# Modulation rows by TensorE, an earlier scaling of x, and a staggered second block

### Which function is being tuned?

```python
c_act = jax.nn.silu(c)
mod = (c_act @ w_ada[l] + b_ada[l])[:, None, :]          # w_ada: 1024 x 6144
shift1, scale1, gate1, shift2, scale2, gate2 = jnp.split(mod, 6, axis=-1)
h = modulate(rmsnorm(x, norm1_w[l]), shift1, scale1)     # h * (1 + scale) + shift, 1024 x 1024
proj = h @ w_in[l]
...
dn_qkv = jax.nn.silu(causal_dwconv(dn_qkv, dn_conv_w[l]))
...
x = x + gate1 * (merged @ w_out[l])
```

### What was edited?

TensorE now sums the scale and the shift itself: c, repeated over 32 columns, is the stationary operand, a quarter (256 columns) of each piece is streamed, and the four quarters go to four column groups of the array and so to four groups of 32 partitions. The row that results is copied by VectorE and turned into columns by two transposes. VectorE no longer sums groups 1 and 0; it normalises all eight tiles of x before the shift is added. ScalarE scales all eight tiles before it splits the first weights, and splits the second block's weights after the first eighth of h. GpSimd copies the taps ahead of its subtraction. The second block's products run two eighths behind the first's. The other three groups are summed as before.

```diff
--- before.py
+++ after.py
@@ -98,6 +98,7 @@
     LATER = (6, 4, 4, 4, 4, 2, 0, 0, 0)
     GROUPS = (1, 0, 2, 3, 4)
     A_SLOTS = KD
+    EARLY_N, FIRST_LAG = 3, 2
     x_high = g.early
 
     xT = lambda k: g.x_k[:, k] if k < PAIRS else x_high[:, k - PAIRS]
@@ -111,10 +112,17 @@
     stage = g.sbk[:, 2:4]
     raw, ld, w_hi, w_lo = g.raw, g.ld, g.w_hi, g.w_lo
     ps = [ph.ps(f"s{i}", [P, S]) for i in range(2)]
+
+
+    ROWS, QUARTER = 2, D // 4
+    row_sb = acc[:, 0, 0:ROWS * QUARTER].rearrange("p (j n) -> p j n", j=ROWS)
     ps_ss, ps_mod = ph.ps("ss", [P, S]), ph.ps("mod", [P, 5 * KD])
+    ps_row = ph.ps("row", [P, ROWS, QUARTER])
+    ps_turn = ps[0][:, 0:ROWS * QUARTER].rearrange("p (j n) -> p j n", j=ROWS)
     ld_small, ld_c, ld_x, ld_a = ph.sem("ld_small"), ph.sem("ld_c"), ph.sems("ld_x", KD), ph.sems("ld_a", A_SLOTS)
     ld_ones, ld_const, ld_mask = ph.sem("ld_ones"), ph.sem("ld_const"), ph.sem("ld_mask")
     st = ph.sems("st", 2)
+    row_done, row_copied, turned = (ph.sem(n) for n in ("row_done", "row_copied", "turned"))
     c_done, acc_done, eps_set = (ph.sem(n) for n in ("c_done", "acc_done", "eps_set"))
     sq_done, sum_done, ss_done, std_done, rtok_done = (ph.sem(n) for n in ("sq_done", "sum_done", "ss_done", "std_done", "rtok_done"))
     diag_done, spread_done, rstd_done, mask_done = (ph.sem(n) for n in ("diag_done", "spread_done", "rstd_done", "mask_done"))
@@ -139,8 +147,10 @@
         def load_a(j, k):
 
             no = j * KD + k
-            if no >= A_SLOTS:
-                sp.wait_ge(acc_done, no - A_SLOTS + 1)
+            if ROWS * KD > no - A_SLOTS >= 0:
+                sp.wait_ge(row_done, no - A_SLOTS + 1)
+            elif no >= A_SLOTS:
+                sp.wait_ge(acc_done, no - A_SLOTS - ROWS * KD + 1)
             sp.dma_start(wa[:, no % A_SLOTS], d["w_ada"][GROUPS[j], k // 4][:, k % 4]).then_inc(ld_a[no % A_SLOTS], 16)
 
         sp.dma_start(c_in[:], d["c"]).then_inc(ld_c, 16)
@@ -223,11 +233,10 @@
         for k in range(KD):
             act.wait_ge(xn_done, k + 1)
             act.activation(xT(k), xT(k), ACT.Copy, scale=g.mod[:, KD + k:KD + k + 1]).then_inc(xs_done, 1)
-            if k == KD - 3:
-                split(0)
-            if k == KD - 2:
+        split(0)
+        for k in range(KD):
+            if k == 1:
                 split(1)
-        for k in range(KD):
             act.wait_ge(hf_done, k + 1)
             act.activation(g.h_hi[:, k], hf[:, k % 2], ACT.Copy).then_inc(hh_done, 1)
             act.activation(g.h_own[:, k], hf[:, k % 2, T0:S], ACT.Copy).then_inc(own_done, 1)
@@ -248,11 +257,10 @@
         def low(n):
             s = n % 2
             pool.wait_ge(hi_done, n + 1)
-            ins = pool.tensor_tensor(w_lo[:, s], raw[:, s, 0:KD * P].rearrange("p (k m) -> p k m", k=KD),
-                                     as_f32(w_hi[:, s]), ALU.subtract)
             if n < N:
-                ins = pool.tensor_copy(taps[:, n], raw[:, s, KD * P:BLK])
-            ins.then_inc(lo_done, 1)
+                pool.tensor_copy(taps[:, n], raw[:, s, KD * P:BLK])
+            pool.tensor_tensor(w_lo[:, s], raw[:, s, 0:KD * P].rearrange("p (k m) -> p k m", k=KD),
+                               as_f32(w_hi[:, s]), ALU.subtract).then_inc(lo_done, 1)
 
         pool.memset(g.eps[:], EPS).then_inc(eps_set, 1)
         for n in range(N + 1):
@@ -266,11 +274,11 @@
             dst, c_k, piece = acc[:, j % 2], g.c_act[:, k:k + 1], wa[:, no % A_SLOTS]
             dve.wait_ge(ld_a[no % A_SLOTS], 16 * (no // A_SLOTS + 1))
             if k == 0:
-                if j >= 2:
-                    dve.wait_ge(mod_done, j - 1)
+                if j >= ROWS + 2:
+                    dve.wait_ge(mod_done, j - ROWS - 1)
                 ins = dve.tensor_scalar(dst, piece, c_k, None, ALU.mult)
             else:
-                dve.wait_ge(acc_done, no)
+                dve.wait_ge(acc_done, no - ROWS * KD)
                 ins = dve.scalar_tensor_tensor(dst, piece, c_k, dst, ALU.mult, ALU.add)
             ins.then_inc(acc_done, 1)
 
@@ -304,32 +312,38 @@
             if k >= 2:
                 dve.wait_ge(sum_done, k - 1)
             dve.tensor_tensor(rstd[:], rstd[:] if k >= 2 else sq[:, 0], sq[:, k % 2], ALU.add).then_inc(sum_done, 1)
-        dve.wait_ge(c_done, 1)
-        for k in range(KD):
-            if k == 4:
-                dve.wait_ge(std_done, 1)
-                dve.reciprocal(rstd_tok[:], std_tok[:]).then_inc(rtok_done, 1)
-                dve.wait_ge(rtok_done, 1)
-                dve.tensor_tensor(hf[:, 0].rearrange("p (t n) -> p t n", t=TILES),
-                                  g.const[:, C_IDENT:C_IDENT + P].unsqueeze(1).to_broadcast([P, TILES, P]),
-                                  rstd_tok[:].unsqueeze(2).to_broadcast([P, TILES, P]), ALU.mult).then_inc(diag_done, 1)
-            condition(0, k)
-        normalise(0)
-        normalise(1)
+        dve.wait_ge(std_done, 1)
+        dve.reciprocal(rstd_tok[:], std_tok[:]).then_inc(rtok_done, 1)
+        dve.wait_ge(rtok_done, 1)
+        dve.tensor_tensor(hf[:, 0].rearrange("p (t n) -> p t n", t=TILES),
+                          g.const[:, C_IDENT:C_IDENT + P].unsqueeze(1).to_broadcast([P, TILES, P]),
+                          rstd_tok[:].unsqueeze(2).to_broadcast([P, TILES, P]), ALU.mult).then_inc(diag_done, 1)
+
+        def row(j):
+            dve.wait_ge(row_done, KD * (j + 1))
+            dve.tensor_copy(row_sb[:, j], ps_row[:, j]).then_inc(row_copied, 1)
+
+        def add_bias(j):
+
+            dve.wait_ge(turned, j + 1)
+            at = slice(GROUPS[j] * KD, (GROUPS[j] + 1) * KD)
+            by_block = "p (q h) -> p q h"
+            cols = ps_turn[:, j].rearrange("p (h q x) -> p q h x", h=2, q=4)[:, :, :, 0]
+            dve.tensor_tensor(g.mod[:, at].rearrange(by_block, h=2), cols,
+                              g.small["b_ada"][:, at].rearrange(by_block, h=2), ALU.add).then_inc(step, 1)
+
+        for k in range(EARLY_N):
+            normalise(k)
+        row(0)
         dve.wait_ge(ld_small, 16 * 4)
-        dve.wait_ge(mod_done, 1)
-        dve.tensor_tensor(g.mod[:, KD:2 * KD], ps_mod[:, KD:2 * KD], g.small["b_ada"][:, KD:2 * KD], ALU.add).then_inc(step, 1)
+        add_bias(0)
         dve.wait_ge(step, 1)
         dve.scalar_tensor_tensor(g.mod[:, KD:2 * KD], g.mod[:, KD:2 * KD], 1.0, g.small["norms"][:, 0:KD],
                                  ALU.add, ALU.mult).then_inc(step, 1)
-        for k in range(KD):
-            condition(1, k)
-            if k < 4:
-                normalise(k + 2)
-        normalise(KD - 2)
-        normalise(KD - 1)
-        dve.wait_ge(mod_done, 2)
-        dve.tensor_tensor(g.mod[:, 0:KD], ps_mod[:, 0:KD], g.small["b_ada"][:, 0:KD], ALU.add).then_inc(step, 1)
+        for k in range(EARLY_N, KD):
+            normalise(k)
+        row(1)
+        add_bias(1)
         dve.wait_ge(step, 3)
         dve.wait_ge(mask_done, 1)
         masked(0)
@@ -344,7 +358,7 @@
             convolve(n)
             for _ in range(LATER[n]):
                 condition(*next(later))
-        dve.wait_ge(mod_done, 5)
+        dve.wait_ge(mod_done, len(GROUPS) - ROWS)
         dve.tensor_tensor(g.mod[:, 2 * KD:5 * KD], ps_mod[:, 2 * KD:5 * KD], g.small["b_ada"][:, 2 * KD:5 * KD], ALU.add)\
            .then_inc(step, 1)
         dve.wait_ge(step, 4)
@@ -357,14 +371,18 @@
 
         def product(*blocks):
 
-            for n in blocks:
-                pe.wait_ge(lo_done, n + 1)
-                if n >= 2:
-                    pe.wait_ge(out_done, n - 1)
-            for k in range(KD):
-                if 0 in blocks:
-                    pe.wait_ge(hl_done, k + 1)
+            if blocks[0] >= 2:
+                pe.wait_ge(lo_done, blocks[0] + 1)
+                pe.wait_ge(out_done, blocks[0] - 1)
+            for step_k in range(KD + FIRST_LAG * (len(blocks) - 1)):
                 for n in blocks:
+                    k = step_k - FIRST_LAG * (n - blocks[0])
+                    if not 0 <= k < KD:
+                        continue
+                    if n < 2 and k == 0:
+                        pe.wait_ge(lo_done, n + 1)
+                    if n == 0:
+                        pe.wait_ge(hl_done, k + 1)
                     s, first = n % 2, cols_of(n).start
                     for i, (w, x) in enumerate(three(w_hi[:, s, k], w_lo[:, s, k], g.h_hi[:, k], g.h_lo[:, k])):
                         for c0 in range(0, S, HALF):
@@ -375,8 +393,27 @@
                     if k == KD - 1:
                         mm.then_inc(mm_done, 1)
 
+        def rows(j, ks):
+
+            for k in ks:
+                no = j * KD + k
+                pe.wait_ge(ld_a[no % A_SLOTS], 16 * (no // A_SLOTS + 1))
+                c_k = g.c_act[:, k:k + 1].to_broadcast([P, P // 4])
+                for q in range(4):
+                    mm = pe.matmul(ps_row[q * 32:(q + 1) * 32, j], c_k, wa[:, no % A_SLOTS, q * QUARTER:(q + 1) * QUARTER],
```

(21 more changed lines are left out.)

### What did one profiled run look like?

How to read it: one execution, slowest core, us unless ns; L and a number is a source line. 1 busy time by engine, 2 the same in 40 slices (tenths; PEclk the granted TensorE clock), 3 DMA queues, 4 the chain that set the end, 5 groups by cost and what they waited for, 6 DMA issues and landing times. The chain is left out here.

```text
span 799.9 us, 13268 instructions; the slowest of 8 cores (782.2 to 799.9 us)
## 1 busy us (share of the span) xinstructions
PE 679.4 (85%) x5439; PEld 570.3 (71%) x5439; DVE 391.5 (49%) x637; ACT 257.3 (32%) x462; POOL 119.3 (15%) x81
## 2 busy tenths in 40 slices
PE   0618898988899958897998999986899979999994
PEld 0317687966666747776886998774468978999994
DVE  3799667337633799981000233233464355444201
ACT  4244322354434424444120222263342022333101
POOL 0021223244133131120221000001531000000000
PEclk9858998789899979998999999999589997999998
DMA  8992773112935876575911898953600999988500
GB/s 263 298 333 100 226 233 119 53 50 77 234 73 129 220 244 171 152 197 167 259 58 39 261 331 226 325 188 99 221 1 6 264 290 338 300 291 266 178 2 27
DMA packets 76734, 146.17 MB, mean 183 GB/s; under 512 B 23105, under 2 KB 42753, under 8 KB 76546
## 3 DMA queue, kind: packets, MB, share of 16 engines
q1 hardware_dynamic: 76674, 145.33, 59.8%
HBM read 123.74 MB, written 21.04 MB: 181 GB/s over the span
## 5 line engine op out<-in xcount | busy, mean ns | idle before, releaser
L1077 PE MATMUL prep_ps_s<-h_hi,h_w_hi 128*128 128x512 f32 x256 | 108.7, 425 | 19.3 <-ACT prep_stage L768 16.4
L1077 PE MATMUL prep_ps_s<-h_lo,h_w_hi 128*128 128x512 f32 x256 | 103.9, 406 | 0.0
L1077 PE MATMUL prep_ps_s<-h_hi,h_w_lo 128*128 128x512 f32 x256 | 103.6, 405 | 0.0
L1077 PEld LDWEIGHTS prep_ps_s<-h_hi,h_w_hi 128*128 128x128 f32 x256 | 49.7, 194 | 36.3 <-issue 14.3
L1941 PE MATMUL tail_ps_b<-tail_h,weights_ring 128*128 128x130 f32 x544 | 63.2, 280 | 0.0
L1941 PEld LDWEIGHTS tail_ps_b<-tail_h,weights_ring 128*128 128x128 f32 x544 | 63.1, 196 | 0.0
L868 POOL TENSOR_TENSOR h_w_lo<-h_raw,h_w_hi 128x1024 fp32r<-128x1024 f32 x15 | 35.9, 2392 | 158.4 <-ACT h_w_hi L749 158.4
L1077 PEld LDWEIGHTS prep_ps_s<-h_hi,h_w_lo 128*128 128x128 f32 x256 | 49.8, 194 | 12.2
L1077 PEld LDWEIGHTS prep_ps_s<-h_lo,h_w_hi 128*128 128x128 f32 x256 | 49.8, 194 | 10.4
L1904 DVE SCALAR_TENSOR_TENSOR tail_u<-tail_ps_b,tail_taps,tail_u 128x128 f32<-128x128 f32 x88 | 30.9, 351 | 42.4 <-ACT tail_u L1848 40.8
L274 DVE SCALAR_TENSOR_TENSOR pa_acc<-table,c_act,pa_acc 128x1024 f32<-128x1024 f32 x35 | 46.8, 1337 | 3.8 <-DMA table<-w_ada_dram 1.4
(11 more groups left out here) (265 smaller groups left out, 1221.8 us busy)
## 6 DMA issues: line engine op xcount, KB each, us to landing
weights_ring<-w_tail_dram SPq DMA_DIRECT2D x79, 512.0 KB, 10.7
table<-w_ada_dram SPq DMA_DIRECT2D x48, 512.0 KB, 14.1
early<-w_tail_dram SPq DMA_DIRECT2D x29, 512.0 KB, 10.6
h_raw<-w_in_dram SPq DMA_DIRECT2D x25, 514.0 KB, 5.7
proj_dram<-prep_stage SPq DMA_DIRECT2D x32, 256.0 KB, 3.3
tables_dram<-table SPq DMA_DIRECT2D x32, 256.0 KB, 5.0
table<-tables_dram SPq DMA_DIRECT2D x16, 512.0 KB, 10.0
table<-proj_dram SPq DMA_DIRECT2D x12, 512.0 KB, 5.4
```

The source lines that it names most:

```text
L1077: mm = pe.matmul(ps[half][:], w, h, start=q == 0 and i == 0, stop=q == KD - 1 and i == 2)
```

### How fast was the old version?

| | us |
|---|---|
| median of 3 runs | 797.9 (797.42 to 799.44) |
| the profiled execution, device time | 801.16 |
| its span, slowest core | 799.9 |
| spans of the eight cores | 782.2 to 799.9 |
| TensorE busy | 679.4 (85%) |
| VectorE busy | 391.5 (49%) |
| ScalarE busy | 257.3 (32%) |
| GpSimd busy | 119.3 (15%) |
| granted TensorE clock, mean on that core | 0.917 |

### Did it help?

The kernel now needs 1.0% less time.

The changed kernel takes 790.99 us (median of 4 runs; its undisturbed runs lie between 790.36 and 791.39) against 798.67 us for the kernel before in the same comparison: a ratio of 0.9898, 95% interval 0.9867 to 0.9929, so about 8 us faster. The profiled execution took 790.36 us, with spans of 775.5 to 789.0 us on the eight cores (before: 782.2 to 799.9).

A forecast was written before the change was run, and what follows sets the result against it. VectorE's chain of shift sums and held-back normalisations was taken to bound the first product. Gains of 3 + 1.3 + 1 = 5.3 us, against perhaps 0.5 us of later loads, gave 793.0 us, range 787.8 to 797.6.

The forecast's parts named there:

- largest term: Start of the products: with 16 sums taken from VectorE, the first eighth reaches TensorE about 3 us earlier.
- three gains: Earlier first products 3 us, smaller hole before block 2 1.3 us, higher clock at the first products 1 us.
- TensorE can take the sums because four column groups run together: TensorE's sums: products into different column groups overlap, so a 256-column piece takes about 0.6 us, 1.2 at 0.50 clock.
- The rival: TensorE's sums: column groups run one after another, 3.8 us a piece, shift near 90 us, kernel about 822; slower 0.08.
- The start of the products: Ahead of the first product: row ends near 53, copy and turn at 55, first eighth near 59, about 3 us earlier.
- TensorE's queue ahead of the shift: Before the shift's row: TensorE first ends its mask rows, perhaps at 44 us, so the row ends near 53.
- the last arrival: Ahead of the shift: its last piece arrives by 50.5 us at the latest, when VectorE began the last sum.
- the 6 that I gave: From row to first product: row near 53, copy and turn at 55, first eighth at TensorE near 59 us.
- GpSimd's first subtraction: Before the first product: ready by 56 us and no longer waiting behind the second block's.
- The stagger: Before block 2: block 0 ends 2.8 us ahead of block 1, so some 1.3 of the 3.22 us hole go.
- The clock of the first products: At the first products: a TensorE that was busy before may find the clock up, saving 1 us.
- passing it on: After the first products: TensorE is busy behind the gain and should pass it on to the kernel's end.

The follow-up runs named there:

- second profile: The whole change, unedited, timed again against the kernel before: 807.77 us beside 818.22, ratio 0.9903.

### Why was the prediction right, and which of its terms were off?

The prediction was 793.0 us in a range of 787.8 to 797.6, with faster at 0.84. The measured 791.0 us, a ratio of 0.9898, lies in it. The mechanism of its largest term held. Of the three gains that were added up one was too small, one of about the right size and one did not come, and a gain that had no term came beside them; that the sum ended as near as it did is in part luck.

**The main cause.** The running sums of the shift on VectorE set when the products could start. TensorE has taken them over, so the shift, and with it h, now waits only for the last piece of the shift's weights to land. In the kernel before VectorE worked on the shift's sums and two normalisations until 57.5 us and the first product started at 62.2 us; after, VectorE is idle for 7.97 us ahead of the shift, the row is complete 1.1 us after its last piece could be used, and the first product starts at 55.2 us (medians of the eight cores). With TensorE's rows and VectorE's new order alone, and neither the stagger nor the new order of ScalarE and GpSimd, the first product started at 56.9 us and the kernel was faster by a ratio of 0.9950 (interval 0.9928 to 0.9973), about half of the whole gain. It is not the order of VectorE's work by itself: with the sums left on VectorE and all the normalising done first, the first product started at 66.1 us and the kernel was slower (1.0044, interval 1.0013 to 1.0075).

**TensorE can take the sums because four column groups run together: right.** The forecast took the overlap from eight instructions of a later stage and reckoned 0.6 us for a piece, and 1.2 us at the low clock. Measured: 1.08 us at the low clock, 0.83 us each in the first four pieces (3.31 us together) and 0.64 us in later ones at the high clock. The rival, four groups one after another and 3.8 us for a piece, did not come. The Trainium skill, on the page "TensorE: Matmul & The Clock Gate", in the part on packing small matmuls by row and column tiling, says that matmuls whose outputs stand in different groups of 32 partitions run at the same time; this trace agrees: four products of 256 columns into four such groups took 1.08 us together, where two of 512 columns, also 1024 in all, took 3.78 us at the same low clock.

**The start of the products: right in kind, too small.** I gave 3 us; it came 7.0 us earlier in the median core and 5.1 us in the slowest. The step that was mis-sized is TensorE's queue ahead of the shift. I let its mask rows end at 44 us, some 4 us later than the 39.8 of the kernel before, and the shift's row near 53. The mask rows ended at 39.2. Four pieces of the scale were summed where TensorE had been idle, from 24.6 us on, the other four as they landed, and the two spreading products between them took 1.98 us instead of 3.78. So the queue no longer set the row: it was complete at 51.2, 1.1 us after its last transfer could be used. I also put the last arrival at 50.5 us at the latest, as the start of VectorE's last sum; in the kernel before the last sum began at 51.8 and the one ahead of it at 50.4. The measured 50.1 lies below that bound too. From the row to the first product it took 5.2 to 6.5 us on the eight cores, against the 6 that I gave. GpSimd's first subtraction was ready at 55.9 us, as forecast (56), and the first product, at 57.1, did not wait for it.

**The order of ScalarE and GpSimd: no term of its own, and at most a small one.** I only noted that the first subtraction would be ready and would not wait behind the second block's. Without the stagger, TensorE's rows were timed with the old order (two tiles of x scaled behind the first weight split, both splits ahead of the first eighth, taps last) and with the new one. With the old order the first product waited for GpSimd's taps on all eight cores, with the new one for the low part of h on all eight. The two differ by 1.1 us at the first product and by 1.8 us at the column sums behind block 5 (130.2 and 128.4 us). Two profiles of the same kernel differ by 0.9 us there, so the size is not settled, and the whole times (ratios 0.9950 and 0.9942) don't resolve it.

**The stagger: right in size at block 2, short of its clock.** Block 1 runs two eighths behind block 0. I counted on 1.3 us of the 3.22 us hole before block 2. The hole shrank to 0.45 us on the slowest core, but the pair of blocks takes longer when the second starts behind (from the first product to the pair's end 26.2 us, and 24.5 without the stagger), so block 2 itself came 1.1 to 2.0 us earlier than without it (82.4 and 81.5 us in two profiles, and 83.5). What I had no term for is the clock behind the hole. Before, block 2 started at the lower clock, its first pair 0.91 us and the next three 1.05 each, and from block 2 to the column sums it took 44.4 us; with the hole nearly gone it took 42.8, and in the kernel before with products of no use put into the hole, 42.8. That is 1.5 us. At the column sums the stagger is worth 3.2 to 4.0 us (128.4 against 125.2 and 124.4). The kernel without it has the ratio 0.9942 (interval 0.9917 to 0.9967) where the whole change has 0.9898 and 0.9903 (0.9867 to 0.9929 and 0.9873 to 0.9932); the intervals overlap a little.

**The clock of the first products: wrong.** I hoped for 1 us there, from a TensorE that had been busy before. TensorE was busier ahead of them, but the granted clock from 50 to 60 us was 0.50 as before, the first pair took 1.19 us again, and on the slowest core the low clock lasted from 57.1 to 65 us where it had lasted from 62.2 to 66.6. On that core eight pairs of products were slow where five had been, an estimated 1.1 us lost (three more at one in 0.85 us instead of 0.47). The pieces of the shift kept TensorE busy 3.49 us of the 5 between 40 and 45 us, where it had done nothing before, and the granted clock there stayed at 0.50:

```profile
40.00:45.00 5.00, 3.49 (x28) 0.60 (x24) 3.27 (x3) 5.00 (x6) 0.00 (x0) 0.50 1.01 352
```

**The sum, and passing it on.** 3 + 1.3 + 1 us less 0.5 made 4.8 us, and 793.0 was given. At the column sums the change is 9.3 us ahead, in its second profile 10.1; the parts add up to that (6.1 without the stagger, 3.5 for the stagger alone). At the end of the kernel 7.7 us are left by the medians, 8.1 by the ratio, with an interval of 5.7 to 10.6 us. On the slowest core of each profile 7.2 us were gained at the column sums. That agrees with the forecast that the later stages pass the gain on; the runs can't tell whether they pass on all of it. For the small parts it is not shown: in the kernel before, products of no use in the hole gained 1.8 us at the column sums and nothing that could be measured at the end (ratio 1.0004, interval 0.9975 to 1.0032, which would also hold the 1.8 us). Whether the later stages took it back stays open. The stagger on the kernel before, 3.5 us ahead at the column sums, is the same: 1.9 us at the end, with an interval that includes nothing (0.9948 to 1.0006).

### What carries over to other kernels?

Where an engine's chain of long elementwise sums stands ahead of the first product and TensorE is idle, give TensorE the sum as a product with few columns of weights, spread over its column groups; look afterwards for what the chain now waits on, here the arrival of the last piece. A hole in TensorE's work is to be counted with the slower products behind it: 3.2 us of idleness cost 1.5 us more here. And count long VectorE operations at their length beside GpSimd's work before moving them there.

### What did the runs show of the hardware that I had not expected?

VectorE and GpSimd held each other up for whole operations. In the kernel that normalises all of x before VectorE's sums of the shift, these sums take 1285 ns, but two that began right behind a GpSimd subtraction of 2.36 us took 3.40 and 3.32 us. In the kernel before, the last two normalisations, from 53.0 us on, took 4.51 us, one of them 3.37, where such an operation takes 1.22 elsewhere. It works both ways: GpSimd's copy of four columns of taps took 1.18 us in the kernel before when it stood beside those normalisations, and 0.18 us later.

```profile
55.26 1.18 POOL L254 COPY pa_taps<-h_raw 128x4 f32<-128x4 f32 x1
...
89.77 0.18 POOL L254 COPY pa_taps<-h_raw 128x4 f32<-128x4 f32 x1
```

The Trainium skill, on the page "SBUF — State Buffer", in the section on who interferes with whom, says that only the port pair shared by the two contends, and as an exclusive lock; the 3.40 us agree with it: an ordinary sum and nearly one subtraction's wait.

The granted clock as it is shown early in a span has to be read with care. Between 25 and 30 us it reads 1.00 both before and after the change:

```profile
25.00:30.00 5.00, 1.60 (x2) 0.84 (x3) 4.55 (x6) 0.13 (x1) 0.00 (x0) 1.00 0.91 293
```

```profile
25.00:30.00 5.00, 5.00 (x40) 2.02 (x36) 1.43 (x2) 0.12 (x2) 0.00 (x0) 1.00 0.95 279
```

The first line is of the kernel before, the second of the kernel after. Two products that spread the factors of the normalising over the partitions are the same in both. They took 3.78 us before, where TensorE had been idle ahead of them for 3.6 us, and 1.98 us after, where the pieces of the scale stood right ahead of them:

```profile
28.40 3.78 PE L394 MATMUL pa_ps_ss<-sbk,const 128*128 128x512 f32 x4 [3.58 <-DVE sbk L313]
```

```profile
27.87 1.98 PE L433 MATMUL pa_ps_ss<-sbk,const 128*128 128x512 f32 x4
```

That is nearly the two to one of the two clock levels, 1.2 and 2.4 GHz. The duration of a known product told the clock here, and the column did not.
